# Norms in one pass by token tile, routing by ranks, and ten constant matmuls between the transposes of two token tiles

**Profile.** The page is one execution under the profiler, slowest core; times in us unless marked ns, Lnnn a source line. Parts: engine busy times, 40 slices in busy tenths (PEclk is TensorE's granted clock), DMA queues, the critical chain, the costliest instruction groups (busy, mean ns, idle before and its releaser), DMA issues.

```text
span 1504.7 us, 18404 instructions
## 1 busy us (share of the span) xinstructions
PE 1306.3 (87%) x7072; PEld 918.1 (61%) x7072; DVE 659.8 (44%) x1295; ACT 517.4 (34%) x962; POOL 82.4 (5%) x164
## 2 busy tenths in 40 slices
PE   6999778799968886999598887999799986979995
PEld 6999556554466454544397456554399974755542
DVE  3885657411154436111441435311369765663113
ACT  3554543222134332221242333222255555432211
POOL 2000610000010000000000000000000025000000
PEclk9999879699978567999799557899989998978998
DMA  7445104499922007699472117499534430174991
GB/s 282 165 162 177 43 28 156 208 367 424 382 90 79 1 32 303 260 416 427 120 216 95 39 50 299 161 425 421 220 126 167 171 139 0 54 306 164 416 426 60
DMA packets 48330, 303.77 MB, mean 202 GB/s; under 512 B 6850, under 2 KB 10114, under 8 KB 13170
## 3 DMA queue, kind: packets, MB, share of 16 engines
q1 hardware_dynamic: 44848, 291.00, 49.3%
q0 software_dynamic: 3104, 11.14, 2.8%
q10 hardware_dynamic: 290, 0.44, 0.1%
HBM read 299.94 MB, written 2.62 MB: 201 GB/s over the span
## 4 chain that ended last, share of the span: by engine, by line
PE 80%; DVE 11%; ACT 5%; issue 3%; DMA 1%; POOL 0%; DVEq 0%; ACTq 0%; POOLq 0%
PE ps L405 20%; PE ps L669 15%; PE ps L423 8%; PE ps L696 8%; PE ps L652 5%; PE ps L706 4%; PE ps L562 2%; PE ps L598 2%; PE ps L618 2%; PE ps L581 2%; PE ps L512 1%; PE ps L580 1%; DVE x L1102 1%; PE ps L525 1%; PE ps L627 1%
## 5 line engine op out<-in xcount | busy, mean ns | idle before, releaser
L405 PE MATMUL ps<-xt_parts,tile_hi 128*128 128x256 f32 x1696 | 315.7, 287 | 17.8 <-DVE tile_lo L1057 17.5
L405 PEld LDWEIGHTS ps<-xt_parts,tile_hi 128*128 128x128 f32 x1696 | 269.9, 194 | 20.4 <-issue 14.9
L1057 DVE TENSOR_TENSOR tile_lo<-ring,tile_hi 128x1024 fp32r<-128x1024 f32 x154 | 188.2, 1224 | 166.4 <-ACT tile_hi L797 165.3
L797 ACT ACTIVATE tile_hi<-ring 128x1024 fp32r<-128x1024 f32 x154 | 163.1, 1063 | 246.8 <-PE ps L405 172.9
L405 PE MATMUL ps<-xt_parts,tile_lo 128*128 128x256 f32 x848 | 241.7, 285 | 0.0
L669 PE MATMUL ps<-ring,xg 128*64 128x512 f32 x1024 | 225.4, 592 | 0.0
L405 PEld LDWEIGHTS ps<-xt_parts,tile_lo 128*128 128x128 f32 x848 | 164.7, 194 | 0.0
L669 PEld LDWEIGHTS ps<-ring,xg 128*64 128x64 f32 x1024 | 73.3, 137 | 143.8 <-issue 143.8
L423 PE MATMUL ps<-tile_hi,lhs_parts 128*128 128x512 f32 x384 | 129.4, 415 | 9.0 <-DVE arena L1202 3.5
L1401 DVE TENSOR_TENSOR y_lo<-ps,y_hi 128x512 fp32r<-128x512 f32 x64 | 44.2, 691 | 202.8 <-ACT y_hi L999 202.8
L696 PE MATMUL ps<-ring,hT 128*64 128x512 f32 x512 | 116.9, 598 | 3.8 <-ACT hT L994 3.8
(11 more groups left out here) (233 smaller groups left out, 1754.2 us busy)
## 6 DMA issues: line engine op xcount, KB each, us to landing
ring<-in_moe_w SPq DMA_DIRECT2D x192, 1024.0 KB, 9.0
ring<-in_ssd_w_in SPq DMA_DIRECT2D x40, 1024.0 KB, 5.0
ring<-in_ssd_w_out SPq DMA_DIRECT2D x16, 1024.0 KB, 4.9
ring<-in_ca_w_in SPq DMA_DIRECT2D x12, 1024.0 KB, 9.7
ring<-in_swa_w_in SPq DMA_DIRECT2D x6, 1024.0 KB, 11.8
ring<-in_swa_w_out SPq DMA_DIRECT2D x4, 1024.0 KB, 4.9
ring<-in_ca_w_out SPq DMA_DIRECT2D x4, 1024.0 KB, 4.8
ln_gb<-in_ln_mix_g POOLq DMA_DIRECT2D x4, 512.0 KB, 4.2
```

Of the source, the lines that this page charges most:

```text
L405: t = pe.matmul(ps[pg % 4][:, c * T:c * T + T], w[:, c, k * P:k * P + P], xt_parts[:, part, k, :], start=k == 0 and m == 0, stop=k == KT - ...
L797: act.activation(hi, w, ACT.Copy).then_inc(S["tile_hi"], 1)
L1057: dve.tensor_tensor(lo, w, hi.bitcast(F32), ALU.subtract).then_inc(S["tile_lo"], 1)
```

**Starting point.**

| | before |
|---|---|
| median of 3 runs | 1504.19 us |
| profiled execution, its own time | 1506.65 us |
| span of the profile | 1504.7 us |
| PE busy | 1306.3 us (87%) |
| DVE busy | 659.8 us (44%) |
| ACT busy | 517.4 us (34%) |
| chain that ended last | PE 80%, DVE 11%, ACT 5%, issue 3%, DMA 1% |

**Reference program.**

```python
D_MODEL, SEQ, DEPTH = 1024, 256, 4      # mixers: 0 = SSD, 1 = sliding window, 2 = chunked, 3 = SSD
def layer_norm(x, g, b):
    mu = jnp.mean(x, axis=-1, keepdims=True)
    xc = x - mu
    return xc * lax.rsqrt(jnp.mean(xc * xc, axis=-1, keepdims=True) + 1e-5) * g + b

def moe_ffn(x, router_w, router_bias, w_gate, w_up, w_down):   # 16 experts in 4 groups, D_FF = 256
    t = x.reshape(b * s, d)
    scores = jax.nn.sigmoid(t @ router_w)
    sel = scores + router_bias
    grp = sel.reshape(-1, 4, 4)
    best = jnp.argmax(jnp.sum(lax.top_k(grp, 2)[0], axis=-1), axis=-1)
    in_group = (jnp.arange(16) // 4)[None, :] == best[:, None]
    _, idx = lax.top_k(jnp.where(in_group, sel, -jnp.inf), 2)
    w = jnp.take_along_axis(scores, idx, axis=-1)
    gates = one-hot of idx, weighted with w / sum(w)
    for e in range(16):
        h = jax.nn.silu(t @ w_gate[e]) * (t @ w_up[e])
        y = y + gates[:, e:e + 1] * (h @ w_down[e])

for i in range(DEPTH):
    mix = mixer_i(x)                    # input projection, mixing, output projection
    x = layer_norm(ALPHA * x + mix, ln_mix_g[i], ln_mix_b[i])
    x = layer_norm(ALPHA * x + moe_ffn(x, ...), ln_ffn_g[i], ln_ffn_b[i])
```

**Patch.**

- The output projection finishes tile 0 of the tokens first in its last two steps, and signals it (`o_tt0`); the last combine of the experts does so too (`c_tt0`). The norm of tile 0 can start then.
- The norm writes only (x - mean) * rstd, in one pass: ScalarE for tile 0 and half of tile 1, VectorE for the other half. Gain and bias are applied where the transposed x is copied out of PSUM, four blocks by each of the two engines. For the experts they are applied again where the gathered tokens are copied (`fill`, two operations in place of one). The row-wise x that the next residual needs gets them later, in four VectorE operations within the next input projection (`x_step`). The last norm keeps two passes, and its tiles are stored one by one.
- Ten matmuls of constants, 512 columns each, stand on TensorE between the transposes of tile 0 and those of tile 1, in all seven turns but the first one of the input.
- Router matmuls, the input projection and the gathers' consumers wait for pairs of blocks in place of all of xT. ALPHA * x, which opens the experts' accumulators, is computed from xT, that of tile 1 ahead of the wait for the routing.
- The routing counts, for each expert in its group and each group, how many beat it, and takes those with rank under 2 (under 1). The window count takes fewer steps, and the one-hot tiles are made ahead of the gates and of the register load.
- The first weight tile of the next mixer is split at the end of the experts, and the table for Exp is loaded right after the mixer's norm.

```diff
+DENSE = 10
+X_BANKS = ((0, 2), (1, 3), (4, 6), (5, 7))
+K_ORDER = [k for pair in X_BANKS for k in pair]
...
             def turn_x(n):
 
                 for tt in range(TT):
-                    if n == 0:
+                    if n > 0 and tt == 1:
+                        for _ in range(DENSE):
+                            pe.matmul(ps[4][:, :], ones_r[:, :], triu_r[:, :].unsqueeze(1).to_broadcast([P, 4, P]), start=True, stop=True)
+                    if n > 0:
+                        pe.wait_ge(S["xn_a"], TT * (n - 1) + tt + 1)
+                    elif tt == 0:
                         pe.wait_ge(S["x_in"], 16)
-                        pe.wait_ge(S["consts"], 7)
-                    else:
-                        pe.wait_ge(S["ln_done"], TT * (n - 1) + tt + 1)
-                    for k in range(KT):
-                        c = (k % 2) * T + tt * P
-                        t = pe.transpose(ps[k // 2][:, c:c + P], x[:, tt, k * P:k * P + P], ident[:])
-                        if tt == TT - 1 and k % 2 == 1:
+                        pe.wait_ge(S["consts"], 10)
+                    for bank, pair in enumerate(X_BANKS):
+                        if n > 0 and tt == 1 and bank == 2:
+                            pe.wait_ge(S["xn_v"], n)
+                        for i, k in enumerate(pair):
+                            t = pe.transpose(x_bank(n, bank)[:, i * T + tt * P:i * T + tt * P + P], x[:, tt, k * P:k * P + P], ident[:])
+                        if tt == TT - 1:
...
+                    for i, k in enumerate(K_ORDER):
+                        if n == 0 and c == 0 and i % 2 == 0:
+                            pe.wait_ge(S["xt_lo"], 4 * L + i // 2 + 1)
...
+                for ct in range(n_ct - 2):
+                    operands(ct)
+                    part(ct, 0)
+                    part(ct, 1).then_inc(S["tile_used"], 1)
...
+                for i, k in enumerate(K_ORDER):
+                    if i % 2 == 0:
+                        xt_wait(2 * L + 1, i // 2)
+                    for tt in range(TT):
                         t = pe.matmul(ps[4][:, tt * NE:tt * NE + NE], xT[:, k, tt * P:tt * P + P], w_rt[:, k, :],
-                                      start=k == 0, stop=k == KT - 1)
+                                      start=i == 0 and tt == 0, stop=i == KT - 1 and tt == TT - 1, skip_group_check=True)
                 t.then_inc(S["rt_ps"], 1)
 
                 if L == 0:
                     pe.wait_ge(S["zeroed"], 12)
-                pe.wait_ge(S["rt_exp"], L + 1)
-                for tt in range(TT):
-                    for half in range(2):
-                        pe.matmul(ps[4 + 2 * tt + half][:, :], alpha_i[:, :], x[:, tt, half * 512:half * 512 + 512],
-                                  start=True, stop=False, skip_group_check=True)
+                for tt in (1, 0):
...
+                    if tt == 0:
+                        pe.wait_ge(S["rt_exp"], L + 1)
+                    for k in range(KT):
+                        pe.matmul(ps[4 + 2 * tt + k // 4][:, (k % 4) * P:(k % 4) * P + P], xT[:, k, tt * P:tt * P + P], alpha_i[:, :],
+                                  start=k % 4 == 0, stop=False, skip_group_check=True)
...
-                for kp in range(4):
-                    act.wait_ge(S["xt_ps"], 4 * n + kp + 1)
-                    x_t = ps[kp][:, :].rearrange("p (a t) -> p a t", a=2)
-                    act.activation(xT[:, 2 * kp:2 * kp + 2, :], x_t, ACT.Copy).then_inc(S["xt_sb"], 1)
+                for bank, pair in enumerate(X_BANKS):
+                    if bank % 2 == 0:
+                        act.wait_ge(S["xt_ps"], 4 * n + bank + 1)
+                        for i, k in enumerate(pair):
+                            src = x_bank(n, bank)[:, i * T:i * T + T]
+                            if n == 0:
+                                ins = act.activation(xT[:, k, :], src, ACT.Copy)
+                            else:
+                                ins = act.activation(xT[:, k, :], src, ACT.Identity,
+                                                     scale=ln_t[:, n - 1, 0, k:k + 1], bias=ln_t[:, n - 1, 1, k:k + 1])
+                        ins.then_inc(S["xt_a"], 1)
...
-                    act.activation(rs[:, tt:tt + 1], mv[:, tt, 1:2], ACT.Sqrt).then_inc(S["ln_root"], 1)
+                    act.activation(rs[:, tt:tt + 1], mv[:, tt, 1:2], ACT.Sqrt, bias=eps_t[:, 0:1]).then_inc(S["ln_root"], 1)
+                    if n == 2 * DEPTH - 1:
+                        continue
+                    act.wait_ge(S["ln_rs"], TT * n + tt + 1)
+                    for half in range(TT - tt):
+                        c = slice(half * 512, half * 512 + 512)
+                        src = x[:, tt, c] if n % 2 == 0 else ps[4 + 2 * tt + half][:, :]
+                        ins = act.activation(x[:, tt, c], src, ACT.Identity, scale=rs[:, tt:tt + 1], bias=nmr[:, tt:tt + 1])
+                    ins.then_inc(S["xn_a"], 1)
+                if n % 2 == 0:
+                    act.activation(warm[:, n:n + 1], rs[:, 0:1], ACT.Exp)
...
-                    act.activation(xg[:, q % 2, 2 * kp:2 * kp + 2, :].rearrange("p k c -> p (k c)"),
-                                   ps[kp if q == 0 else 3][:, :], ACT.Copy).then_inc(S["fill_sb"], 1)
+                    for k in (2 * kp, 2 * kp + 1):
+                        ins = act.activation(xg[:, q % 2, k, :], ps[kp if q == 0 else 3][:, (k % 2) * T:(k % 2) * T + T], ACT.Identity,
+                                             scale=ln_t[:, 2 * L, 0, k:k + 1], bias=ln_t[:, 2 * L, 1, k:k + 1])
+                    ins.then_inc(S["fill_sb"], 1)
...
+                if L < DEPTH - 1:
+                    tile_high(L + 1, 0)
+                    tile_high(L + 1, 1)
...
+            def residue(n, bank):
+
+                dve.wait_ge(S["xt_hi"], 2 * n + bank + 1)
+                both = slice(X_BANKS[bank][0], X_BANKS[bank][1] + 1, 2)
+                dve.tensor_tensor(xt_parts[:, 1, both, :], xT[:, both, :], xt_parts[:, 0, both, :].bitcast(F32), ALU.subtract)\
+                    .then_inc(S["xt_lo"], 1)
+
+            def xt_evac(n):
+
+                for bank, pair in enumerate(X_BANKS):
+                    if bank % 2 == 1:
+                        dve.wait_ge(S["xt_ps"], 4 * n + bank + 1)
+                        for i, k in enumerate(pair):
+                            src = x_bank(n, bank)[:, i * T:i * T + T]
+                            if n == 0:
+                                ins = dve.tensor_copy(xT[:, k, :], src)
+                            else:
+                                ins = dve.tensor_scalar(xT[:, k, :], src, ln_t[:, n - 1, 0, k:k + 1], ln_t[:, n - 1, 1, k:k + 1], ALU.mult, ALU.add)
+                        ins.then_inc(S["xt_v"], 1)
+                    if n % 2 == 0 and bank > 0:
+                        residue(n, bank - 1)
+                if n % 2 == 0:
+                    residue(n, 3)
+
+            def x_step(L, i):
+
+                n = 2 * L - 1
+                if i == 0:
+                    dve.wait_ge(S["lngb_in"], 32 * L)
+                tt, part = i % 2, i // 2
+                if part == 1:
+                    dve.wait_ge(S["x_new"], 4 * (L - 1) + tt + 1)
+                dve.tensor_tensor(x[:, tt, :], x[:, tt, :], ln_gb[:, part, :], (ALU.mult, ALU.add)[part]).then_inc(S["x_new"], 1)
...
+                def moments(tt, ins):
+                    link(ins)
+                    dve.bn_aggr(mv[:, tt, :], st[:, tt, :, :]).then_inc(S["ln_stats"], 1)
+
+                def factors(tt):
+                    dve.wait_ge(S["ln_root"], TT * n + tt + 1)
+                    link(dve.reciprocal(rs[:, tt:tt + 1], rs[:, tt:tt + 1]))
+                    dve.scalar_tensor_tensor(nmr[:, tt:tt + 1], mv[:, tt, 0:1], -1.0, rs[:, tt:tt + 1], ALU.mult, ALU.mult)\
+                        .then_inc(S["ln_rs"], 1)
+
+                if mixer:
+                    residual(0)
+                statistics(0, 0)
+                moments(0, statistics(0, 1))
+                if mixer:
+                    factors(0)
+                    residual(1)
+                    statistics(1, 0)
+                else:
+                    statistics(1, 0)
+                    factors(0)
+                moments(1, statistics(1, 1))
+                factors(1)
+                if n < 2 * DEPTH - 1:
+                    dve.wait_ge(S["ln_rs"], TT * n + 2)
+                    dve.tensor_scalar(x[:, 1, 512:1024], source(1, 1), rs[:, 1:2], nmr[:, 1:2], ALU.mult, ALU.add).then_inc(S["xn_v"], 1)
+                    return
...
-                for part in (residual, statistics, scale) if n % 2 == 0 else (statistics, scale):
-                    for tt in range(TT):
-                        part(tt)
...
+                def ranks(values, n_sets, at):
+
+                    beats, ties = (flat[:, at + m * 16 * n_sets:at + (m + 1) * 16 * n_sets].rearrange("p (g e j) -> p g e j", e=4, j=4)
+                                   for m in range(2))
```

(122 more changed lines are left out.)

224 lines of the change are left out of this document (99 added, 125 removed).

**After the run.** New time over old: 0.9534, so faster.

The changed kernel takes 1433.55 us (median of 4 runs, 1431.69 to 1435.43) against 1503.77 us of the kernel before on the same chip: ratio 0.9534, 95% interval 0.9517 to 0.9550. The span of the profiled execution fell from 1504.7 to 1432.7 us.

A forecast was written before the change was run, and what follows sets the result against it. TensorE was taken to bound expert loops and projections, waiting in a serial chain around each norm. Savings of 48 us (entries), 21 (turns to a mixer) and 1 (last norm), less 2 of costs, sum to 68: 1436 us, range 1418 to 1456.

The forecast's parts named there:

- What bounds the stretch around a norm: Around each norm TensorE waits in a serial chain of VectorE, ScalarE and its own small matmuls; 29.9 us in layer 1.
- these entries: Four stretches from the last output matmul to the experts: about 11 us saved each, 1 more in gathers, 48 in all.
- gathers at a higher clock: At each of four entries to the experts, gathers that start at a higher clock save 1 us more.
- The norm and the transposes: Behind the last output matmul: tile 0 normalized at 1.5 us, tile 1 at 4.4, transposes ended at about 6, not 12.9.
- The ten constants: Between the tiles' transposes: 2 to 4 us, about what tile 1 needs, so the transposes stay near full clock.
- The router: Ahead of the experts: begins 0.8 us after the transposes and takes 4 to 7 us, not 7.0.
- The routing chain: Behind the router: loses some ten steps of 0.2 us and the register load, 9.1 us becoming 6 to 6.5.
- The turns to a mixer: From the experts to the next input projection, 18.7 us at layer 2: about 7 us saved, three times 21.
- The higher clock at the projection's start: At the input projection behind the experts: one of four reasons for the about 7 us saved per turn.
- The costs: Two fills for one and four x steps, lying beside TensorE's work: 2 us.
- The last norm: At the kernel's last norm: 1 us saved.
- The way to a slower kernel: Expert loop waits, constants at half clock (seven times 2 us), fills 0.3 us in 64 places: 1515 us; slower 0.03.

**Why the prediction was right.**

The forecast was 1436 us (1418 to 1456) and a faster kernel; 1433.55 us was measured, 70.2 us less than before. The main cause is the shorter serial chain between two stages: the norm starts on tile 0 while TensorE still works on tile 1, writes x once, and is copied out by two engines. With the constants taken out and the old selection of experts put back, the kernel still took 1441.97 us, so 61.5 of the 70.2 us are left; with only the early start of tile 0 taken away it took 1451.28 us, 17.7 us more than the changed kernel. The other parts of the 61.5 us have no run of their own. By the traces of layer 1's entry, the norm gives 5.9 of the 7.7 us that this stretch is shorter in the first of these two runs, the copy out of PSUM 0.4 and the shorter way from the chosen experts to the first gather 1.3. That the sum came within 3 us is in part luck: transposes that ended 0.6 to 2.4 us late in each layer were offset by a router at the short end of its range, and a start that was not in the sum (4.6 us) stood against mixers that grew by 4.2, where all costs together were put at 2.

- **What bounds the stretch around a norm** was said to be a serial chain of VectorE, ScalarE and small matmuls. Right: from the last output matmul to the first gather layer 1 took 30.6 us, now 20.0, and in all four layers 123.4 and 79.1. The forecast gave these entries 48 us in sum, and 44.3 came. One of its 12 us per layer was for gathers at a higher clock; the clock over the first 4 us of the gathers was 0.50 to 0.57 before, and 0.57 in three layers and 1.00 in one after, and the expert loops became 0.7 us shorter each.
- **The norm and the transposes.** Tile 0 was expected to be normalized 1.5 us behind the last matmul and tile 1 at 4.4; 2.3 and 5.0 us were measured. The next step missed: the transposes were to stay near full clock and end at about 6 us, and they ended at 8.2. The ten constants were priced at 2 to 4 us and took 3.60 us from the end of tile 0's transposes, as the clock had fallen to half while they ran (0.57 from 555 to 558 us); they ended 2.4 us after tile 1 was ready. The reason given, that the clock was still full after a pause of 4 us, overlooked that it fell a moment later: in the kernel before it was 1.00 from 728 to 732 us and 0.52 from 732 to 736, and in the changed one it fell in the middle of work (0.74 over tile 0's transposes).
- **The router** was to take 4 to 7 us in place of 7.0. It took 3.75, at a granted clock of 1.00. Without the constants it took 7.01 us again, so they carry this term. The Trainium skill, "TensorE: Matmul & The Clock Gate", Part 1, says that the default state of the clock is the throttled one and that activity releases it, with two levels, 1.2 and 2.4 GHz. The two levels agree with this trace (granted clock 0.50 and 1.00); but in the router of the kernel before TensorE was busy for 7.00 of 7.01 us and the clock stayed at 0.50. There the rows differ from that sentence, and the measurement decides.
- **The routing chain** was to shrink from 9.1 to between 6 and 6.5 us. From the router's end to the first one-hot tile 6.6 us were measured. The forecast did not see that the matmuls of ALPHA * x, now of 128 columns each and partly ahead of the choice, hold TensorE until 568.9 us, 0.9 us after the experts are chosen; so the ranks are worth less than their shorter chain. With the old selection put back the four entries grew by 3.5 us in sum.
- **The turns to a mixer** were to give 21 us, and gave 22.8 up to the second weight unit, but not for all the reasons given. The higher clock at the projection's start was counted as a gain of the change with its constants. Over the first 3 us of the projection it was 0.50 in all three turns before and 1.00, 1.00 and 0.53 after; without any constants it was 1.00, 1.00 and 0.50, so they were not what brought it there and held up the transposes. With the constants kept ahead of the experts alone it was 1.00, 0.50 and 0.50, and the kernel still took 1425.95 us, 7.6 us less than the changed one. And the forecast took the turn to layer 2, 18.7 us, as the measure of all three: in that one VectorE had waited for the landing of a small transfer before it made the low parts of x, which it no longer does, so its projection begins 7.8 us sooner, against 5.0 in the turn to layer 1.
- **The costs** were put at 2 us. The expert loops with two copies in place of one became no longer in sum (507.3 and 504.6 us), but only as less of them ran at half clock: where the clock was full throughout, a loop took 125.0 us, and 124.5 in layer 2 of the kernel before with the constants added, so the doubled copies cost about 0.5 us a loop, 2 us in four. The rest of the mixers grew by 4.2 us, of which the rows do not show how much the later operations on x cost: it was 504.2 us in the kernel before and 505.9 in the same kernel with the constants added. The last norm gave 1.8 in place of 1. Not in the sum at all was the start: the first projection begins 3.0 us earlier, which with the rest of that stretch makes 4.6 us.
- **The way to a slower kernel** named three things. An expert loop that gives the early start back by waiting for weights did not come: a loop took 125.0 to 126.5 us against 126.0 to 127.2. Constants at half clock did come in part: in six of the seven turns their granted clock was 0.59 to 0.77. Doubled copies of 0.3 us in 64 places, 19 us in all, came to the 2 us above.

**What to carry to other kernels.**

Where a stage needs all of what the one before wrote, let the last steps of TensorE finish one tile of the output first, and run the norm's statistics on it while the other is still being computed; here taking that away cost 17.7 us. Matmuls of constants in a pause paid only where weight-bound small matmuls followed that a full clock halves, and there although they outlasted the pause by 2.4 us; ahead of a dense projection they cost, and in the kernel before, where the pause was 0.6 us, cost and gain were equal. Fewer of them were not tried. Look at the stage behind each one by itself, since a sum of 13 us won and 7 us lost looked like a gain of 5.

**What was not expected of the hardware.**

- Ten 512-column matmuls of constants took 2.5 us in the one turn where the granted clock was 1.00 throughout, and 3.2 to 4.1 us in the other six, in which the clock changed while they ran. In the kernel before they brought nothing in sum (1504.08 to 1504.19 us).
- The 32 router matmuls of 16 columns need 219 ns each at half clock (7.01 us) and 117 ns at full clock (3.75 us), though each is paired with a weight load of 128 columns; at half clock they kept the engine busy all the time, and the clock did not rise.
- The clock can fall inside dense work. With the old selection of experts the first pair of two expert loops ran at half clock for about 10 us and made these loops 5.1 us longer each, with the same order of matmuls as in the changed kernel, where it stayed full; all four runs of that kernel lay between 1450.68 and 1455.05 us. What tipped it is not shown. Differences of a few microseconds between variants of such a kernel are therefore not by themselves the price of the instructions edited; the cut by stages shows where they arise.
